# The wide GpSimd work of the state-space groups moved to VectorE

## The chip, the core and the metric

The kernel runs on one core of a Trainium2 chip. The core's engines are TensorE (PE, matrix products), VectorE (DVE), ScalarE (ACT), GpSimd (POOL) and SyncE (SP, which issues most of the DMAs). Each runs its own list of instructions in order; they meet through semaphores. The metric is the time of one execution on the device in microseconds; lower is better.

## What is computed

A two-layer backbone over 512 latent tokens and 256 context tokens, 1024 wide, all in 32-bit floating point. Layer 0 is attention (16 heads in 4 groups). Layer 1, which the change touches, is a bidirectional Mamba-2 scan with 32 heads of 64 columns in 8 groups of 4 heads:

```python
z, xbc, dt = split_cols(u @ w_in, SSM_SPLITS)
xbc = jax.nn.silu(dwconv_centered(xbc, conv_w, conv_b))     # width 3, then x, B, C
...
def step(h, inp):                                           # one chunk of 128 tokens
    CB = jnp.einsum('blgn,bsgn->bgls', Cc, Bc)
    y_diag = jnp.einsum('bgls,blsgr,bsgrp->blgrp', CB, Lm, xg)
    y_off = jnp.einsum('blgn,bgrpn->blgrp', Cc, hg) * jnp.exp(acum)...
    h_new = jnp.exp(acum[:, -1]) * h + jnp.einsum('bsgn,bsgr,bsgrp->bgrpn', Bc, w_end, xg)
...
y = yf + rev(yb_rev) + d_skip[:, None] * xs
y = gated_rms_norm(y, z, norm_w) @ w_out
```

The scan runs forward and backward; context chunks come first and feed the state of the latent ones.

## The kernel before

Products with the accuracy of 32 bits are made of three: each operand is split into a high part (type fp32r, a rounding copy by ScalarE) and a low part (operand minus high part), and `mm3` accumulates high x high, high x low and low x high. So each operand needs a copy by ScalarE and a subtraction by VectorE or GpSimd before TensorE can use it.

The 8 groups run as a hardware loop over the first 7 (`ssd(g, False)` on each engine) and once more without the next group's work (`ssd(7, True)`). In pass g TensorE does, in this order:

- token transposes `tokens(0..2)` of the convolved x and B (L2067), with the z product in between (`z`, weights of tiles 4 and 5 of the group), then `log_decays(0)` and `cb(0)`, the C·B product of the first chunk;
- five state steps i (two context, then latent; forward chunk FWD[i] and backward chunk BWD[i] together): each adds B times weighted x into `ybank[0]`; behind each step stands half a tile of the projection of the next group (`next_part`, L2013);
- four output chunks c: the diagonal products with Mhi/Mlo, then `y_off(c)`, the product of C with the stored states Hhi/Hlo, then half a tile of projection, `cb(c+1)`, `log_decays(c+2)`, the transpose of the normed output of chunk c-1 (L2171) and another half tile.

`cb(c+1)` waits for `s_y_diag_d`, the VectorE sum y2 = diagonal part + xD (L1466), since both use one PSUM bank. `y_off(0)` waits for the last state half.

ScalarE makes the high parts (whi L810, xwhi L920, Hhi L956/L957, Mhi L926), the decays (L915), the middle tap, the tanh of SiLU (L872), squares (L892) and norm (L896). VectorE evacuates PSUM, does the outer taps (L1311, L1313), SiLU (L1324), the low parts xtlo, btlo, xwlo, bflo, Mlo, the decayed states (hdec L1436, hcur L1445) and the gated output (L1477 the sum, L1481 times sz).

GpSimd does per group: `weight_lo` (L1537), the low half of each of six weight tiles of 128 x 1024 for the next group; `weighted` (L1710), x times its decay weight for five steps in two halves of 256; `state_lo` (L1716, L1717), the low half of the states of steps 1 to 4, two of 256; `times_d` (L1702), x times D for four chunks of 256; and `inv_sqrt` (L1533), one column to the power -0.5 for each chunk's norm. Weight tiles of w+0 to w+5 are used by projection tiles 0 to 3 and by z; their buffers whi/wlo are two deep, the raw ones three deep here, and SP loads the next raw tile when `s_weight_lo` says that a slot is free.

Of the kernel before, what the change touches and what calls it, by code (L numbers as in the profile page):

```python
# [16 lines left out]
P = 128  # L17
# [43 lines left out]
def build(nc, io):  # L61
# [984 lines left out]
    def _(dve):  # L1046
# [343 lines left out]
            return ap.rearrange("p d h -> p (d h)")[:, d0 * GH:d1 * GH].unsqueeze(2).broadcast_to([P, (d1 - d0) * GH, n])  # L1390

        dve.wait_ge(s_running_sums, 5)

        def weighted_lo(g, i):
            dve.wait_ge(s_x_weighted_hi, STEPS * g + i + 1)
            V_.tensor_tensor(xwlo[:, i % 2], xw[:, i % 2], f(xwhi[:, i % 2]), ALU.subtract).then_inc(s_x_weighted_lo, 1)  # L1396
# [13 lines left out]
        def cb_lo(g, c):  # L1410
            dve.wait_ge(s_cb_decayed_hi, LT * g + c + 1)
            V_.tensor_tensor(Mlo[:], Mf[:], f(Mhi[:]), ALU.subtract).then_inc(s_cb_decayed_lo, 1)

        def ssd(g, last):
            G = g + 1
            dve.wait_ge(s_triangles, TRI_STEPS + 1)
            if not last:
                group_taps(G)
            V_.tensor_copy(GP[:], TAB[:].rearrange("p r (d h) -> p r d h", d=DIRS)[:, :, :, ds(GH * g, GH)]).then_inc(s_group_columns, 1)
            V_.tensor_copy(gsel[:], eye2[:].rearrange("p (d h) -> p d h", d=DIRS)[:, :, ds(GH * g, GH)]).then_inc(s_group_rows, 1)  # L1420
            dve.wait_ge(s_tokens_hi, g + 1)
            V_.tensor_tensor(xtlo[:], xt[:, CT:TT, :], f(xthi[:]), ALU.subtract).then_inc(s_tokens_lo, 1)
            dve.wait_ge(s_tokens_out, 3 * g + 3)
            V_.tensor_tensor(btlo[:], psT[:, 0:TOK].rearrange("p (t d) -> p t d", t=TT), f(bthi[:]), ALU.subtract).then_inc(s_b_tokens_lo, 1)
            weighted_lo(g, 0)
            weighted_lo(g, 1)
            dve.wait_ge(s_bc_hi, g + 1)
            V_.tensor_tensor(bflo[:, 0, :], U[2][:, CTX:TOK], f(bfhi[:, 0, :]), ALU.subtract)
            V_.tensor_tensor(bflo[:, 1, :], U[3], f(bfhi[:, 1, :]), ALU.subtract).then_inc(s_bc_lo, 1)
            dve.wait_ge(s_z_tanh, g + 1)  # L1430
            V_.scalar_tensor_tensor(sz, thz[:], 1.0, psS[:, :], ALU.add, ALU.mult).then_inc(s_z_silu, 1)
            dve.wait_ge(s_group_columns, g + 1)
            for i in range(STEPS):
                if i:
                    dve.wait_ge(s_state_new, STEPS * g + i)
                    V_.tensor_tensor(by_head(hdec[:], HD), by_head(hcur[:], HD), per_head(GP[:, R_DEC + i], 0, DIRS, HD),  # L1436
                                     ALU.mult).then_inc(s_state_decayed, 1)
                    dve.wait_ge(s_state_decayed, (STEPS - 1) * g + i)
                dve.wait_ge(s_state_added, STEPS * g + i + 1)
                if i == 0:  # L1440
                    V_.tensor_copy(hcur[:], ybank[0]).then_inc(s_state_new, 1)
                else:
                    if i > 1:
                        dve.wait_ge(s_state_lo, LT * g + i - 1)
                    V_.tensor_tensor(hcur[:], hdec[:], ybank[0], ALU.add).then_inc(s_state_new, 1)  # L1445
                if i + 2 < STEPS:
                    weighted_lo(g, i + 2)
                if i == 0:
                    decay_sum(g, 0)
                    cb_times(g, 0)  # L1450
                if i == 2:
                    cb_lo(g, 0)
                if i == 3 and not last:
                    taps_ctx(G, 0)
            if not last:
                taps_lat(G, 0)
                taps_ctx(G, 1)
            dve.wait_ge(s_y1_stored, 16 * g + 16)
            decay_sum(g, 1)
            V_.tensor_copy(gnorm[:], normh[:, ds(2 * g, 2)]).then_inc(s_group_norm_columns, 1)  # L1460
            for c in range(LT):
                n = LT * g + c
# [18 lines left out]
                V_.tensor_tensor(yg, y2, sz[:, c * GW:(c + 1) * GW], ALU.mult).then_inc(s_y_gated1, 1)  # L1481
                if c < LT - 2:
                    decay_sum(g, c + 2)
                variance1(g, c)
                if c == 0 and not last:
                    silu(G, 0)
                if c == 1 and not last:
                    taps_lat(G, 1)
                if c == 2 and not last:
                    silu(G, 1)  # L1490
                    taps_ctx(G, 2)
            if not last:
                taps_lat(G, 2)
                silu(G, 2)
                taps_lat(G, 3)
                silu(G, 3)

        with dve.Fori(0, SSM_GROUPS - 1) as g:
            ssd(g, False)
# [21 lines left out]
    def _(pool):  # L1521
# [138 lines left out]
            return ap.unsqueeze(2).broadcast_to([P, ap.shape[1], n])  # L1660

        def ssd(g, last):
            w = W_SSM + 6 + 6 * g
            G = g + 1
            pool.wait_ge(s_group_columns, g + 1)
            pool.wait_ge(s_tokens_out, 3 * g + 2)
            weighted(g, 0)
            weighted(g, 1)
            if not last:
                weight_lo(w, 1, 0)  # L1670
            weighted(g, 2)
            weighted(g, 3)
            weighted(g, 4)
            if not last:
                weight_lo(w + 1, 0, 1)
            else:
                for c in range(2):
                    weight_lo(W_OUT1 + c, (W_OUT1 + c) % 2, c)
            for i in range(1, STEPS):
                state_lo(g, i)  # L1680
            if not last:
                weight_lo(w + 2, 1, 2)
            for c in range(LT):
                n = LT * g + c
                if c == 0:
                    times_d(g, 0)
                if c < LT - 1:
                    times_d(g, c + 1)
                if c == 1 and not last:
                    weight_lo(w + 3, 0, 0)  # L1690
                if c == 3 and not last:
                    weight_lo(w + 4, 1, 1)
                pool.wait_ge(s_y_variance, n + 1)
                inv_sqrt(yrs[:, 0:1], yvv[:, 0:1], 1, s_y_rstd)
            if not last:
                weight_lo(w + 5, 0, 2)

        def times_d(g, c):

            if c >= 2:  # L1700
                pool.wait_ge(s_y_diag_d, LT * g + c - 1)
            G_.tensor_tensor(by_head(xD[:, c % 2], HD), by_head(xt[:, CT + c, :], HD), per_head(GP[:, R_D, 0, :], HD),  # L1702
                             ALU.mult).then_inc(s_x_d, 1)

        def weighted(g, i):

            if i >= 2:
                pool.wait_ge(s_x_weighted_lo, STEPS * g + i - 1)
            for d, u in ((0, FWD[i]), (1, BWD[i])):
                done = G_.tensor_tensor(by_head(xw[:, i % 2, d * GW:(d + 1) * GW], HD), by_head(xt[:, u, :], HD),  # L1710
                                        per_head(GP[:, R_WE + i, d, :], HD), ALU.mult)
            done.then_inc(s_x_weighted, 1)

        def state_lo(g, i):
            pool.wait_ge(s_state_hi, LT * g + i)
            G_.tensor_tensor(Hlo[:, i - 1, 0, :], hcur[:, 0:GW], f(Hhi[:, i - 1, 0, :]), ALU.subtract)  # L1716
            G_.tensor_tensor(Hlo[:, LT - i, 1, :], hcur[:, GW:2 * GW], f(Hhi[:, LT - i, 1, :]),  # L1717
                             ALU.subtract).then_inc(s_state_lo, 1)

        with pool.Fori(0, SSM_GROUPS - 1) as g:  # L1720
            ssd(g, False)
# [564 lines left out]
```

## Time and profile before

| | |
|---|---|
| median of 3 runs | 1720.91 us (1718.54 to 1722.96) |
| the profiled execution | 1720.79 us, span 1719.5 us |
| TensorE busy | 1442.2 us, 84% |
| VectorE busy | 978.0 us, 57%, 1613 instructions |
| ScalarE busy | 760.5 us, 44% |
| GpSimd busy | 658.0 us, 38%, 449 instructions |
| mean granted clock of TensorE | 0.917 |
| first / last state-space group | start at about 1005 / end at about 1605 us |

The busy time of an engine counts only its own instructions; a wait for a semaphore is idle time. A row of the timeline has, in brackets, the idle time before the instruction and what ended it. Between instructions that overlap in the pipeline the start-to-start distance is shorter than the duration shown.

### The profile page before, as it was taken

To read this page: it belongs to the slowest core of one execution; us is meant where nothing else is said; L and a number is where in the kernel's file an instruction comes from. 1 tells how busy PE (TensorE), PEld (TensorE's weight loads), DVE (VectorE), ACT (ScalarE), POOL (GpSimd) and SP (SyncE) were. 2 spreads that over 40 slices of the span, in tenths; PEclk is the share of its full clock that TensorE was granted. 3 is DMA by queue.
4 is the path that set the end of the run, shared out by engine and by line. 5 is a ranking of instruction groups with operands and counts; after the bars stand their busy time and mean duration, and the time that the engine had idled before them with its cause. 6 is when DMAs were issued, how large, how long until landed. Compare 5 with 4: busy or idle time off the path is not lost.

```text
span 1719.5 us, 23187 instructions
## 1 busy us (share of the span) xinstructions
PE 1442.2 (84%) x8312; PEld 1269.8 (74%) x8312; DVE 978.0 (57%) x1613; ACT 760.5 (44%) x1553; POOL 658.0 (38%) x449
## 2 busy tenths in 40 slices
PE   0477789989999999969995899888988989887797
PEld 0366778888888888867884787877877787876575
DVE  7764465565556565553305666666667676666232
ACT  4433244544444444542315545555545455544331
POOL 5443242424332342321223153535344453544143
PEclk9988888998998899988997899999999999996799
DMA  7332211211121111204502110111111111110441
GB/s 258 123 123 98 74 37 47 86 53 46 46 83 54 46 58 52 75 25 168 181 25 92 40 62 25 61 37 61 37 49 61 37 61 35 51 64 10 157 138 61
DMA packets 37813, 124.39 MB, mean 72 GB/s; under 512 B 5248, under 2 KB 5504, under 8 KB 37760
## 3 DMA queue, kind: packets, MB, share of 16 engines
q1 hardware_dynamic: 33152, 113.20, 19.2%
q10 hardware_dynamic: 4608, 10.49, 1.9%
q8 instruction: 33, 0.54, 0.1%
q14 instruction: 20, 0.16, 0.0%
HBM read 108.99 MB, written 14.68 MB: 72 GB/s over the span
## 4 chain that ended last, share of the span: by engine, by line
PE 45%; DVE 19%; issue 14%; POOL 11%; ACT 9%; DMA 2%; ACTq 0%; DVEq 0%; POOLq 0%; SPq 0%
PE psL L1757 11%; POOL wlo L1537 4%; PE psC L1757 3%; PE psS L1732 3%; DVE Yst L1061 3%; PE psS L1734 3%; PE psS L1733 3%; PE psV L1732 3%; POOL xw L1710 3%; PE psL L2013 2%; PE psV L1734 2%; PE psV L1733 2%; PE psL L1732 2%; PE psL L1733 2%; PE psL L1734 2%
## 5 line engine op out<-in xcount | busy, mean ns | idle before, releaser
L1537 POOL TENSOR_TENSOR wlo<-wraw,whi 128x1024 fp32r<-128x1024 f32 x120 | 295.1, 2461 | 558.3 <-ACT whi L581 316.1
L1757 PE MATMUL psL<-hhi,whi 128*128 128x512 f32 x320 | 133.4, 417 | 0.0
L1757 PE MATMUL psL<-hlo,whi 128*128 128x512 f32 x320 | 131.6, 411 | 0.0
L1757 PE MATMUL psL<-hhi,wlo 128*128 128x512 f32 x320 | 131.1, 410 | 0.0
L1757 PE MATMUL psC<-hhi,whi 128*128 128x256 f32 x320 | 97.7, 305 | 29.0 <-ACT QR L628 21.3
L2013 PE MATMUL psL<-h1hi,whi 128*128 128x512 f32 x256 | 104.5, 408 | 0.0
L1198 DVE TENSOR_TENSOR PTlo<-psT,PThi 128x256 fp32r<-128x256 f32 (+3 forms) x96 | 68.1, 710 | 61.8 <-ACT PThi L710 61.1
L2013 PE MATMUL psL<-h1lo,whi 128*128 128x512 f32 x256 | 102.9, 402 | 0.0
L2013 PE MATMUL psL<-h1hi,wlo 128*128 128x512 f32 x256 | 102.6, 401 | 0.0
L1732 PE MATMUL psV<-PThi,Vhi 128*128 128x256 f32 (+1 forms) x224 | 72.4, 323 | 35.5 <-DVE PTlo L1198 24.5
L710 ACT ACTIVATE PThi<-psT 128x256 fp32r<-128x256 f32 (+3 forms) x96 | 58.7, 611 | 97.2 <-PE psT L1858 95.9
L1575 POOL TENSOR_TENSOR Qlo<-QR,Qhi 128x768 fp32r<-128x768 f32 x16 | 29.4, 1835 | 184.9 <-ACT Qhi L638 184.9
L1601 POOL TENSOR_TENSOR product<-wraw,csilu 128x1024 f32<-128x1024 f32 x32 | 76.4, 2388 | 57.5 <-ACT product L718 57.5
L1757 PE MATMUL psC<-hhi,wlo 128*128 128x256 f32 x320 | 97.1, 304 | 0.0
L1757 PE MATMUL psC<-hlo,whi 128*128 128x256 f32 x320 | 95.7, 299 | 0.0
L1165 DVE TENSOR_REDUCE smax<-psS 128x1 f32<-128x256 f32 (+3 forms) x96 | 68.0, 709 | 45.9 <-PE psS L1734 45.3
L1757 PEld LDWEIGHTS psC<-hhi,whi 128*128 128x128 f32 x320 | 66.5, 208 | 30.9 <-issue 30.7
L581 ACT ACTIVATE whi<-wraw 128x1024 fp32r<-128x1024 f32 x56 | 58.7, 1052 | 62.0 <-PE psV L1734 61.7
L1732 PEld LDWEIGHTS psV<-PThi,Vhi 128*128 128x128 f32 x224 | 49.3, 220 | 41.5 <-DVE PTlo L1198 31.9
L1710 POOL TENSOR_TENSOR xw<-xt,GP 128x256 f32<-128x256 f32 x80 | 60.4, 783 | 41.9 <-DVE xwlo L1396 32.8
L1732 PE MATMUL psS<-whi,h1hi 128*128 128x256 f32 x256 | 74.4, 291 | 0.0
L697 ACT ACTIVATE PR<-psS,nmax,rq 128x768 f32<-128x768 f32 (+1 forms) x48 | 40.8, 849 | 75.5 <-DVE nmax L1173 75.5
(371 smaller groups left out, 4780.1 us busy)
## 6 DMA issues: line engine op xcount, KB each, us to landing
wraw<-in_w_ssm SPq DMA_DIRECT2D x48, 512.0 KB, 3.2
wraw<-in_w_in SPq DMA_DIRECT2D x40, 512.0 KB, 3.9
wraw<-in_w_out SPq DMA_DIRECT2D x32, 512.0 KB, 3.7
wraw<-in_w_ada_late SPq DMA_DIRECT2D x27, 512.0 KB, 3.3
wraw<-in_w_ada SPq DMA_DIRECT2D x16, 512.0 KB, 3.9
X<-in_xc SPq DMA_DIRECT2D x12, 512.0 KB, 8.2
y_spill<-Yst SPq DMA_DIRECT2D x16, 384.0 KB, 2.5
X<-y_spill ACTq DMA_DIRECT2D x16, 384.0 KB, 3.0
```

The costliest lines, as they stand in the source:

```text
L581: A_.activation(whi[:, par], wraw[:, slot], ACT.Copy).then_inc(s_weight_hi, 1)
L710: A_.activation(PThi[:, a // P:TT, (pb % 2) * P:(pb % 2 + 1) * P], psT[:, a:TOK].rearrange("p (t q) -> p t q", q=P), ACT.Copy).then_inc(s_ ...
L1165: V_.reduce_max(smax[:, p], psS[:, a:TOK], AX.X).then_inc(s_score_max, 1)
L1198: V_.tensor_tensor(PTlo[:, a // P:TT, q], psT[:, a:TOK].rearrange("p (t q) -> p t q", q=P), f(PThi[:, a // P:TT, q]), ALU.subtract).then_i ...
L1537: G_.tensor_tensor(wlo[:, par], wraw[:, slot], f(whi[:, par]), ALU.subtract).then_inc(s_weight_lo, 1)
L1601: G_.tensor_tensor(product0[:], wraw[:, 2 + hs % 2].rearrange("p a b -> p (a b)"), csilu[:, v, :], ALU.mult).then_inc(s_modulation_product, 1)
L1710: done = G_.tensor_tensor(by_head(xw[:, i % 2, d * GW:(d + 1) * GW], HD), by_head(xt[:, u, :], HD), per_head(GP[:, R_WE + i, d, :], HD), A ...
L1732: PE_.matmul(out, a_hi, b_hi, start=start, stop=False, skip_group_check=True)
L1733: PE_.matmul(out, a_hi, b_lo, start=False, stop=False, skip_group_check=True)
L1734: return PE_.matmul(out, a_lo, b_hi, start=False, stop=stop, skip_group_check=True)
L1757: last = PE_.matmul(out, a, b, start=i == 0, stop=i == 3 * KT - 1, skip_group_check=True)
L2013: last = PE_.matmul(out, (whi, whi, wlo)[m][:, q2, k, :], (h1hi, h1lo, h1hi)[m][:, k, toks], start=j == 0, stop=j == 3 * KT - 1, skip_grou ...
```

## The change

In the state-space groups VectorE does `weight_lo`, `weighted`, `state_lo` and `times_d`, with the same shapes, buffers and semaphores. GpSimd keeps only the four `inv_sqrt` of each group. The pieces are placed by hand in VectorE's list: weighted(0) and (1) before xtlo; weighted(2) and (3) after the first two xwlo; the weight halves of w+0 before z_silu, of w+1 in state step 2, of w+2 after the taps of tile 1's context, of w+3 in chunk 1, of w+4 in chunk 3, of w+5 at the end; state_lo(i-1) in step i right before hcur is overwritten, the last one after the weight half of w+2; times_d one chunk ahead. The weight halves outside the loop (first group, output projection after the first two chunks) stay on GpSimd. VectorE waits once, before the loop, for the last weight half of the first group.

```diff
         dve.wait_ge(s_running_sums, 5)
+        dve.wait_ge(s_weight_lo, W_SSM + 6)
...
+        def times_d(g, c):
+
+            if c >= 2:
+                dve.wait_ge(s_y_diag_d, LT * g + c - 1)
+            V_.tensor_tensor(by_head(xD[:, c % 2], HD), by_head(xt[:, CT + c, :], HD), heads(GP[:, R_D, 0, :]),
+                             ALU.mult).then_inc(s_x_d, 1)
+
+        def weighted(g, i):
+
+            if i >= 2:
+                dve.wait_ge(s_x_weighted_lo, STEPS * g + i - 1)
+            for d, u in ((0, FWD[i]), (1, BWD[i])):
+                done = V_.tensor_tensor(by_head(xw[:, i % 2, d * GW:(d + 1) * GW], HD), by_head(xt[:, u, :], HD),
+                                        heads(GP[:, R_WE + i, d, :]), ALU.mult)
+            done.then_inc(s_x_weighted, 1)
+
+        def state_lo(g, i):
+            dve.wait_ge(s_state_hi, LT * g + i)
+            V_.tensor_tensor(Hlo[:, i - 1, 0, :], hcur[:, 0:GW], f(Hhi[:, i - 1, 0, :]), ALU.subtract)
+            V_.tensor_tensor(Hlo[:, LT - i, 1, :], hcur[:, GW:2 * GW], f(Hhi[:, LT - i, 1, :]),
+                             ALU.subtract).then_inc(s_state_lo, 1)
+
+        def ssm_weight_lo(w, par, slot):
+
+            dve.wait_ge(s_weight_hi, w + 1)
+            V_.tensor_tensor(wlo[:, par], wraw[:, slot], f(whi[:, par]), ALU.subtract).then_inc(s_weight_lo, 1)
+
         def ssd(g, last):
...
+            dve.wait_ge(s_group_columns, g + 1)
+            dve.wait_ge(s_tokens_out, 3 * g + 2)
+            weighted(g, 0)
+            weighted(g, 1)
             dve.wait_ge(s_tokens_hi, g + 1)
             V_.tensor_tensor(xtlo[:], xt[:, CT:TT, :], f(xthi[:]), ALU.subtract).then_inc(s_tokens_lo, 1)
...
             weighted_lo(g, 0)
             weighted_lo(g, 1)
+            weighted(g, 2)
+            weighted(g, 3)
...
+            if not last:
+                ssm_weight_lo(w, 1, 0)
             dve.wait_ge(s_z_tanh, g + 1)
...
                     if i > 1:
+                        state_lo(g, i - 1)
                         dve.wait_ge(s_state_lo, LT * g + i - 1)
                     V_.tensor_tensor(hcur[:], hdec[:], ybank[0], ALU.add).then_inc(s_state_new, 1)
...
                 if i == 0:
+                    weighted(g, 4)
...
                 if i == 2:
+                    if not last:
+                        ssm_weight_lo(w + 1, 0, 1)
+                    else:
+                        for c in range(2):
+                            ssm_weight_lo(W_OUT1 + c, (W_OUT1 + c) % 2, c)
                     cb_lo(g, 0)
...
             if not last:
                 taps_lat(G, 0)
                 taps_ctx(G, 1)
+                ssm_weight_lo(w + 2, 1, 2)
+            state_lo(g, STEPS - 1)
             dve.wait_ge(s_y1_stored, 16 * g + 16)
             decay_sum(g, 1)
+            times_d(g, 0)
...
                 if c < LT - 2:
                     decay_sum(g, c + 2)
+                if c < LT - 1:
+                    times_d(g, c + 1)
                 variance1(g, c)
...
                 if c == 1 and not last:
                     taps_lat(G, 1)
+                    ssm_weight_lo(w + 3, 0, 0)
                 if c == 2 and not last:
                     silu(G, 1)
                     taps_ctx(G, 2)
+                if c == 3 and not last:
+                    ssm_weight_lo(w + 4, 1, 1)
             if not last:
                 taps_lat(G, 2)
                 silu(G, 2)
                 taps_lat(G, 3)
                 silu(G, 3)
+                ssm_weight_lo(w + 5, 0, 2)
```

GpSimd's `ssd` loses the same calls and is left with the wait for `s_y_variance` and `inv_sqrt` for each chunk.

## Rows read from the trace of the kernel before

**Rows 1.** Page, busy us (share of the span) and instructions of each engine.
```profile
PE 1442.2 (84%) x8312; PEld 1269.8 (74%) x8312; DVE 978.0 (57%) x1613; ACT 760.5 (44%) x1553; POOL 658.0 (38%) x449
```
**Rows 2.** Stretches: busy of PE, PEld, DVE, ACT, POOL; granted clock; DMA share, GB/s.
```profile
1313.00:1390.00 77.00, 68.46 (x434) 60.88 (x433) 51.81 (x79) 40.70 (x93) 35.54 (x33) 0.96 0.14 48
1329.00:1332.00 3.00, 3.00 (x16) 3.00 (x15) 2.82 (x5) 1.58 (x2) 1.41 (x2) 0.50 0.00 0
1356.30:1359.20 2.90, 2.90 (x8) 2.30 (x7) 2.26 (x6) 2.40 (x10) 0.03 (x1) 0.50 0.00 0
```
**Rows 3.** Timeline of TensorE, one group: start, duration, instruction, idle before and releaser.
```profile
1312.72 0.88 PE L2067 MATMUL psT<-ident,X 128*128 128x128 f32 x6 [0.58 <-ACT xt L934]
...
1327.68 0.33 PE L1732 MATMUL psS<-bfhi 128*128 128x128 f32 x1 [3.48 <-DVE X L1431]
...
1348.24 0.47 PE L1732 MATMUL psS<-Hhi,bfhi 128*128 128x512 f32 x1 [0.65 <-POOL Hlo L1717]
...
1354.20 0.33 PE L1732 MATMUL psS<-bfhi 128*128 128x128 f32 x1 [2.27 <-DVE X L1466]
...
1372.39 0.33 PE L1732 MATMUL psS<-bfhi 128*128 128x128 f32 x1 [0.33 <-DVE X L1466]
...
1384.83 0.44 PE L2171 MATMUL psV<-ident,ynm 128*128 128x128 f32 x2 [0.89 <-ACT ynm L896]
...
1389.82 0.87 PE L2067 MATMUL psT<-ident,X 128*128 128x128 f32 x6 [0.58 <-ACT xt L934]
```
**Rows 4.** GpSimd's groups by line, 1000 to 1590 us: busy us, mean ns, idle before.
```profile
L1537 POOL TENSOR_TENSOR wlo<-wraw,whi 128x1024 fp32r<-128x1024 f32 x45 | 115.1, 2558 | 148.9 <-ACT whi L810 148.9
L1710 POOL TENSOR_TENSOR xw<-xt,GP 128x256 f32<-128x256 f32 x80 | 60.4, 783 | 41.9 <-DVE xwlo L1396 32.8 <-ACT xt L934 9.1
L1716 POOL TENSOR_TENSOR Hlo<-hcur,Hhi 128x256 fp32r<-128x256 f32 x32 | 30.8, 962 | 47.6 <-ACT Hhi L957 47.6
...
L1702 POOL TENSOR_TENSOR xD<-xt,GP 128x256 f32<-128x256 f32 x31 | 18.6, 611 | 0.0
```
**Rows 5.** VectorE's groups by line and shape, the same stretch and columns.
```profile
L1396 DVE TENSOR_TENSOR xwlo<-xw,xwhi 128x512 fp32r<-128x512 f32 x40 | 52.9, 1340 | 0.0
...
L1445 DVE TENSOR_TENSOR hcur<-hdec,psS 128x512 f32<-128x512 f32 x32 | 22.0, 688 | 19.4 <-POOL Hlo L1717 18.1 <-PE psS L1734 0.7
L1401 DVE TENSOR_TENSOR Wm<-X 128x512 f32<-128x512 f32 x31 | 21.3, 688 | 10.6 <-ACT X L915 10.5
...
L1477 DVE TENSOR_TENSOR X<-X 128x256 f32<-128x256 f32 x30 | 12.6, 420 | 0.2
...
L1422 DVE TENSOR_TENSOR xtlo<-xt,xthi 128x1024 fp32r<-128x1024 f32 x8 | 9.8, 1225 | 37.2 <-ACT xthi L936 37.2
...
L1428 DVE TENSOR_TENSOR bflo<-X,bfhi 128x512 fp32r<-128x512 f32 x8 | 8.8, 1096 | 0.0
```
**Rows 6.** Timeline of VectorE, the same group; the last row is of the last group.
```profile
1320.97 3.48 DVE L1396 TENSOR_TENSOR xwlo<-xw,xwhi 128x512 fp32r<-128x512 f32 x2
...
1376.61 0.95 DVE L1324 SCALAR_TENSOR_TENSOR X<-CTH,X 128x768 f32<-128x768 f32 x1
...
1380.35 2.52 DVE L1481 TENSOR_TENSOR X<-X 128x256 f32<-128x256 f32 x1
...
1551.61 1.28 DVE L1396 TENSOR_TENSOR xwlo<-xw,xwhi 128x512 fp32r<-128x512 f32 x2
```
**Rows 7.** Timeline of GpSimd, the same group.
```profile
1376.77 1.19 POOL L1533 TENSOR_TENSOR yrs<-yvv,half 128x1 f32<-128x1 f32 x1 [3.77 <-DVE yvv L1383]
1380.20 2.39 POOL L1537 TENSOR_TENSOR wlo<-wraw,whi 128x1024 fp32r<-128x1024 f32 x1 [2.24 <-ACT whi L810]
```
**Rows 8.** Timeline of ScalarE, the same group.
```profile
1349.63 1.04 ACT L810 ACTIVATE whi<-wraw 128x1024 fp32r<-128x1024 f32 x1
```
**Rows 9.** Timeline of the last group: GpSimd, then TensorE.
```profile
1560.44 5.58 POOL L1537 TENSOR_TENSOR wlo<-wraw,whi 128x1024 fp32r<-128x1024 f32 x2
...
1578.06 0.77 PE L1732 MATMUL psS<-Hhi,bfhi 128*128 128x512 f32 x1 [1.28 <-POOL Hlo L1717]
```

More of the change, by code:

```diff
@@ L1412, in cb_lo, with heads @@
             V_.tensor_tensor(Mlo[:], Mf[:], f(Mhi[:]), ALU.subtract).then_inc(s_cb_decayed_lo, 1)
+        def heads(ap):
+            return ap.unsqueeze(2).broadcast_to([P, GH, HD])
+        def times_d(g, c):
[18 more added lines that the diff above has]
+            V_.tensor_tensor(wlo[:, par], wraw[:, slot], f(whi[:, par]), ALU.subtract).then_inc(s_weight_lo, 1)
         def ssd(g, last):
             G = g + 1
+            w = W_SSM + 6 + 6 * g
             dve.wait_ge(s_triangles, TRI_STEPS + 1)
@@ L1448, in ssd @@
                 if i == 0:
+                    weighted(g, 4)
+                if i == 0:
                     decay_sum(g, 0)
@@ L1662, in ssd @@
         def ssd(g, last):
[L1663 to L1682, printed above, removed]
             for c in range(LT):
                 n = LT * g + c
[L1685 to L1692, printed above, removed]
                 pool.wait_ge(s_y_variance, n + 1)
                 inv_sqrt(yrs[:, 0:1], yvv[:, 0:1], 1, s_y_rstd)
[L1695 to L1718, printed above, removed]
         with pool.Fori(0, SSM_GROUPS - 1) as g:
```

## The prediction

> **What bounds the kernel now.** I read the busy line of the page first, then the table of stretches, then, for one whole group of the loop, the idle gaps of TensorE in the timeline, and only then who ends them. TensorE is busy for 84% of the span, VectorE 57%, ScalarE 44%, GpSimd 38% [rows 1]. The change touches only the eight state-space groups, about 615 of 1719.5 us. One group runs from one second token transpose (1312.72) to the next (1389.82), 77.1 us [rows 3], with TensorE busy 68.5, VectorE 51.8 and GpSimd 35.5 us of 77 [rows 2]. So no engine but TensorE is near full, and the time that can be won or lost lies in TensorE's gaps: 3.48 us before the first C·B product cb(0), 0.65 before the first off-diagonal product y_off(0), 2.27 before cb(1), 0.33 before cb(3), 0.89 before the last output transpose, 0.58 before the token transpose of the next group [rows 3], 8.2 us in all. To them comes a loss of clock: behind the first and the third gap the granted clock is 0.50, that is 1.2 GHz in place of 2.4, for about 3 us each [rows 2], some 1.5 us of work lost each time.
>
> GpSimd stands behind one gap by name (Hlo, 0.65) and behind that of 2.27 through xD: times_d(0) was queued behind a weight half of 2.4 us. It also stands behind the slowest VectorE rows. The product L1481, 256 wide, took 2.52 us at 1380.35, where its neighbour of the same width takes 0.42 [rows 5, 6]; GpSimd's weight half ran from 1380.20 to 1382.59 [rows 7]. The two xwlo took 3.48 us beside GpSimd and 1.28 in the last group, where GpSimd began only behind them [rows 6]; their mean is 1340 ns, that of an equally wide one 688 [rows 5]. I read this as exclusion: a VectorE instruction with two SBUF inputs and a GpSimd one do not run at once. It works the other way too: a one-column power took 1.19 us, ending 0.40 after a VectorE product beside it [rows 6, 7].
>
> **What moves, and its price.** Per group GpSimd loses 6 weight halves (2558 ns), 10 halves of weighted inputs (783), 8 of state (962 for the first of each two) and 4 skip products (611) [rows 4]. VectorE gets the same 28 instructions. Its price for them: 1024 wide 1.22 us alone, 512 wide 0.69, 256 wide 0.42 [rows 5]; in a row the second of two costs 0.09 less (1.28 for two of 0.69 [rows 6]), so I take 1.15 and 0.35. That the weighted inputs read one operand by broadcast isn't in a VectorE row of that width; I bound it by the plain 256 wide ones, 0.35 to 0.42. Sum: 6 x 1.15 + 22 x 0.35 = 14.6 us, at most 16.6 by the prices of instructions alone. Exclusion gives back about 9 us: 2.2 at the xwlo pair, 1.4 at a third one, 2.1 at L1481, 1.3 at the last SiLU, 0.9 at the two bflo (1096 against 600 [rows 5]), 0.8 at hdec, 0.3 at Mlo. VectorE then has 51.8 - 9 + 14.6 = 57 of 77 us: no throughput bound. What counts is its order, since each moved piece now stands in one queue with work that TensorE waits for. Five places:
>
> 1. Before cb(0). From xtlo on VectorE is the last to finish. It loses 2.2 (xwlo) and 0.9 (bflo) and gains four weighted halves (1.4) and a weight half (1.15) ahead of z_silu: 0.5 us earlier. The gap goes from 3.48 to 3.0. weighted(0) and (1) go into VectorE's idle time before xtlo and cost nothing; if that cover went, 1.4.
>
> 2. The state loop. The waits for GpSimd's Hlo before hcur go (18.1 us in eight groups, 2.3 each [rows 5]). VectorE gets weighted(4), a weight half and three state halves of two (0.7 + 1.15 + 2.1). TensorE is packed with the next group's projection here, so the loop's faster chain buys it nothing; hcur of the last step comes 2.3 us earlier (0.5 of place 1, 2.5 of exclusion and 2.3 of waits against 4.0 of moved work, the rest from VectorE's idle time), but ScalarE must first do the decays, so its next copies come 2.2 earlier. The two new waits on VectorE's own results cost 0.1 each.
>
> 3. y_off(0) and cb(1): here the change hurts and heals at once. The last state half, on which y_off(0) waits, is now behind taps_lat(0), taps_ctx(1) and the weight half w+2 in VectorE's queue, and the last waits for ScalarE's whi (1349.63, 1.04 long [rows 8]). With that one 2.2 us earlier: 1347.45 + 1.05 + 0.1 + 1.15 + 0.7 = 1350.45 against 1348.2 now. The gap of 0.65 grows to about 3.5 (TensorE itself comes 0.7 earlier). But xD now takes 0.35 us right after it, so the gap of 2.27 before cb(1) is gone: y_off and the half projection behind it take 3.5 us, cb(1) starts at 1354.0 against 1354.20 [rows 3]. The low clock falls one half projection sooner and costs the same. Result -0.2.
>
> 4. cb(3). The weight half w+3 (1.15) is put between taps_lat(1) and the sum y2(2), on which cb(3) waits (0.33 now, so no slack): -0.3 carried over + 1.15 = 0.8 later.
>
> 5. The end of the group. L1481 sheds 2.1 us and the wait before the last transpose shortens, but the weight half w+4 is put before taps_lat(2), and the chain from there is serial: taps, tanh, taps, tanh, token copy by ScalarE, token transpose (its wait of 0.58 now names that copy [rows 3]). The variance before it comes 0.5 earlier, the half costs 1.15: the next transpose is 0.6 us late. The power for the last rstd waits behind that half as in [rows 6, 7], 1.6 in place of 0.55; the transpose behind it comes 0.4 late, inside the same 0.6. The weight half w+5 still ends ahead of its use by z. Weight loads on SP wait for these halves, but each slot has tens of us until its next use.
>
> The places are links of one chain, not to be added up: the period is what the last shows, +0.6 us, seven times: +4.2. In the last group there are no projections to cover anything, and GpSimd's two weight halves of 5.58 us stand in the state chain [rows 9]. On VectorE they are 2.3 us, behind hcur(2). Step by step: cb(0) 0.6 late (four weighted halves, little exclusion to shed), hcur(2) 3 early, of which two weight halves and the decays on ScalarE take back all but hcur(4) 1.2 and y_off(0) 2.2 us early (1578.06 now [rows 9]). After it TensorE, at 1.2 GHz, is the bound, and 2.2 stays. The new wait ahead of the loop is for a GpSimd half that ends while VectorE still does the last SiLU: nothing. Sum: 1720.8 (the profiled run's own time; span 1719.5) + 4.2 - 2.2 = 1722.8; the median of before is 1720.9, so 1723.
>
> One rule of the Trainium skill speaks against the change. VectorE: DVE Perf Modes, section "The DRAIN you can't avoid", says that the next operation doesn't start until the pipe has emptied. The pair above contradicts it in part (1.28, not 2 x 0.69 [rows 6]). By the rule the 28 instructions would cost 0.07 to 0.09 us more each, some 0.5 us of it on the path per group: 1726 in place of 1723.
>
> **The rivals.**
> (a) Clock lost once more. The new gaps are 3.0, 3.5, 1.5 (cb(3)) and 1.2 us (token transpose). Today gaps of 3.48 and 2.27 are each followed by a low stretch [rows 2, 3]; if each group gets one more, it costs 1.5 us: 7 x 1.5 = 10.5, so 1733. It decides from half of the groups on. Against it: two gaps become smaller.
> (b) Clock kept. If the 3.0 us before cb(0), or the single gap in place of two around y_off(0), is short enough for 2.4 GHz to stay, 1.5 us per group come back: 1723 - 10.5 = 1712. For it: fewer gaps; against: 2.27 us was enough to lose it.
> (c) Queueing is dearer than by hand: the chains of places 3 to 5 pass VectorE a dozen times, and each hand-over that finds a moved half in front costs up to 1.15. Two more per group: 7 x 2.3 = 16, so 1739.
> (d) Exclusion counts for more: if ScalarE and VectorE chains at the end of the group win the whole 2.1 us of L1481 and the weight half w+4 finds a gap, the next transpose comes 0.9 us early and not 0.6 late: 1720.8 - 6.3 - 2.2 = 1712.
>
> **How the numbers follow.** Chances: the forecast, near even, 0.42; (a) 0.22; (c) 0.13; (b) and (d) 0.23 together. The likeliest case has 1718 to 1728 for itself (0.5 us per group either way and the last group's 2.2 between 0 and 4). For 8 in 10 I go to 1711 below and to 1737 above. A measurement of this kernel tells from no change what is over 0.3%, 5.2 us: faster (below 1715.7) 0.22, slower (above 1726.1) 0.36, same 0.42.
>
> **What would show it.** Right: VectorE's L1481 back to 0.42 and xwlo to 0.69; the gap before y_off(0) some 3.5 us, named after Hlo on VectorE, and none before cb(1); cb(3) waiting 1.5; a token transpose some 1.2; a period of 77.7; VectorE busy 57 to 59 of 77. Wrong: if y_off(0) waits over 5 us or a group has three low stretches, it is slower; if the period is below 76.5, the weight halves found gaps that I filled.

## The result, and the profile after

The changed kernel takes 1737.38 us (median; 1726.25 to 1739.76), the kernel before beside it 1719.93 (1711.08 to 1725.3): a ratio of 1.0094 [1.0068, 1.012], slower by 0.9%, some 16 to 17 us, and the interval leaves out 1. The profiled execution took 1728.3 us, 9 below that median, and came to the first group 7.7 us earlier than the profiled one of before (the second token transpose of the first group starts at 997.01 against 1004.67), by work that the change doesn't touch: up to 990 us TensorE's granted clock is 0.93 there and 0.92 in the profiled run of before. So the loop is read by its own length.

The page of the kernel after, its first part and the first line of the chain:

```profile
span 1726.8 us, 23160 instructions
...
PE 1433.3 (83%) x8312; PEld 1264.0 (73%) x8312; DVE 1019.5 (59%) x1833; ACT 760.0 (44%) x1553; POOL 417.9 (24%) x229
...
PE 54%; DVE 21%; ACT 9%; issue 9%; POOL 3%; DMA 3%; ACTq 0%; DVEq 0%; SPq 0%; POOLq 0%
```

Against [rows 1], GpSimd gave up 240 us of work and 220 instructions, and VectorE took 220 instructions for only 41.5 us more: 189 ns for each, less than half of what even the shortest of them lasts. The rest is exclusion that went away. In the groups of VectorE by line, 1000 to 1590 us (busy us, mean ns, then idle before), all moved kinds and the xwlo beside them:

```profile
L1443 DVE TENSOR_TENSOR wlo<-wraw,whi 128x1024 fp32r<-128x1024 f32 x44 | 53.6, 1219 | 6.6 <-ACT whi L810 6.6
L1430 DVE TENSOR_TENSOR xw<-xt,GP 128x256 f32<-128x256 f32 x77 | 27.9, 419 | 2.5 <-ACT xt L934 2.2
L1397 DVE TENSOR_TENSOR xwlo<-xw,xwhi 128x512 fp32r<-128x512 f32 x40 | 26.7, 685 | 0.0
...
L1436 DVE TENSOR_TENSOR Hlo<-hcur,Hhi 128x256 fp32r<-128x256 f32 x32 | 13.6, 424 | 8.1 <-DVE hdec L1476 5.1 <-PE psS L1739 2.0 <-ACT Hhi L957 0.8
...
L1422 DVE TENSOR_TENSOR xD<-xt,GP 128x256 f32<-128x256 f32 x29 | 12.1, 417 | 0.0
L1466 DVE TENSOR_TENSOR bflo<-X,bfhi 128x512 fp32r<-128x512 f32 x8 | 5.5, 684 | 0.0
```

xwlo fell from 1340 to 685 ns and bflo from 1096 to 684 [rows 5]. The prices by instruction were right, and the kernel is slower all the same. The stretches, columns as in [rows 2] (one group, then the two parts of it with a low clock):

```profile
1314.00:1394.00 80.00, 69.27 (x432) 62.05 (x432) 57.11 (x106) 40.20 (x93) 4.43 (x4) 0.94 0.14 46
1352.50:1359.00 6.50, 5.66 (x13) 4.47 (x14) 2.78 (x8) 0.00 (x0) 0.00 (x0) 0.50 0.24 81
1328.60:1331.60 3.00, 3.00 (x15) 3.00 (x15) 0.92 (x2) 0.91 (x2) 0.00 (x0) 0.50 0.97 321
```

In the kernel before, the 0.50 stretches of [rows 2] are those of one group. From the second group on, three of six groups have these two of 3.4 us, and the other three have a single one of 6.8 behind cb(0) and none behind cb(1). The fourth group of before:

```profile
1250.40:1257.10 6.70, 5.86 (x27) 5.87 (x28) 4.22 (x6) 1.58 (x2) 2.72 (x5) 0.50 0.23 93
1257.20:1312.00 54.80, 50.37 (x312) 43.75 (x311) 37.15 (x61) 29.67 (x74) 23.19 (x21) 1.00 0.11 38
```

So each of these six groups of before has 6.8 us of low clock. In the changed kernel five of the six have 10.2 and one has 6.8.

The changed kernel's group of 1314 to 1394 in TensorE's timeline, which answers to [rows 3]:

```profile
1314.01 0.87 PE L2072 MATMUL psT<-ident,X 128*128 128x128 f32 x6 [0.76 <-ACT xt L934]
...
1328.40 0.35 PE L1737 MATMUL psS<-bfhi 128*128 128x128 f32 x1 [2.92 <-DVE X L1471]
...
1353.34 0.77 PE L1737 MATMUL psS<-Hhi,bfhi 128*128 128x512 f32 x1 [4.34 <-DVE Hlo L1437]
...
1377.28 0.33 PE L1737 MATMUL psS<-bfhi 128*128 128x128 f32 x1 [1.48 <-DVE X L1517]
...
1389.29 0.44 PE L2176 MATMUL psV<-ident,ynm 128*128 128x128 f32 x2 [0.65 <-ACT ynm L896]
...
1394.46 0.88 PE L2072 MATMUL psT<-ident,X 128*128 128x128 f32 x6 [0.70 <-ACT xt L934]
```

cb(0) waits a little less, cb(1) no more at all, cb(3) 1.48; and y_off(0) waits 4.34 us where it waited 0.65. It is the same in every group. TensorE's waits from 1010 to 1560 us (us in total, times, longest):

```profile
PE psS L1737 <- DVE Hlo L1437: 30.4, 7, 4.3
PE psS L1737 <- DVE X L1471: 20.5, 7, 2.9
PE psS L1737 <- DVE X L1517: 10.3, 7, 1.5
PE psV L2176 <- ACT ynm L896: 4.5, 7, 0.7
PE psT L2072 <- ACT xt L934: 4.3, 6, 0.8
```

The period (second token transpose to the next, mean of six from the second group on) is (1552.46 - 1077.42) / 6 = 79.17 us, against (1543.38 - 1082.73) / 6 = 76.77 before: +2.40. The first group grew by 2.35. From the last group's token transpose to its last output transpose it took 60.69 against 61.76, -1.1. That is 7 x 2.4 - 1.1 = +15.7 us. It agrees with the two medians (+17.5); the 7.7 of before the loop explain why the single profiled run shows half of it. From the second token transpose of the first group to the end it is 714.8 us before and 729.8 after. Who ends the 4.34 us is in VectorE's timeline (start, duration, instruction, idle before and releaser):

```profile
1343.81 0.68 DVE L1476 TENSOR_TENSOR hdec<-hcur,GP 128x512 f32<-128x512 f32 x1
1344.97 0.43 DVE L1436 TENSOR_TENSOR Hlo<-hcur,Hhi 128x256 fp32r<-128x256 f32 x1 [0.48 <-DVE hdec L1476]
1345.31 0.42 DVE L1437 TENSOR_TENSOR Hlo<-hcur,Hhi 128x256 fp32r<-128x256 f32 x1
1345.77 0.69 DVE L1486 TENSOR_TENSOR hcur<-hdec,psS 128x512 f32<-128x512 f32 x1
1347.91 0.75 DVE L1311 SCALAR_TENSOR_TENSOR X<-psL,gtap,X 128x511 f32<-128x511 f32 x1 [1.46 <-ACT X L864]
...
1351.30 1.22 DVE L1443 TENSOR_TENSOR wlo<-wraw,whi 128x1024 fp32r<-128x1024 f32 x1 [0.95 <-ACT whi L810]
1352.44 0.42 DVE L1436 TENSOR_TENSOR Hlo<-hcur,Hhi 128x256 fp32r<-128x256 f32 x1
1352.78 0.42 DVE L1437 TENSOR_TENSOR Hlo<-hcur,Hhi 128x256 fp32r<-128x256 f32 x1
...
1360.17 0.69 DVE L1408 TENSOR_TENSOR Mf<-Wm,psS 128x512 f32<-128x512 f32 x1 [4.48 <-PE psS L1739]
```

The last state is whole at 1346.46, its high half (L956 and L957, by ScalarE) at 1347.2. The low half needs 0.76 us of VectorE and is done at 1353.20: it stood behind four taps, idle time of 1.46, and a weight half that itself waited 0.95 for ScalarE. The later row is cb(1)'s price: Mf waits for the C·B product, which comes at 1360 although nothing stands before it but TensorE at half the clock.

### The profile page after: what moved, and what is told of

Same layout as the page of the kernel before. It is cut to its first block, busy times and chain, and to the rows that moved or that the text cites. A ratio compares the mean times of both kernels' runs of the same rounds, so it can differ in the third digit from the quotient of the medians.

```text
span 1726.8 us, 23160 instructions
## 1 busy us (share of the span) xinstructions
PE 1433.3 (83%) x8312; PEld 1264.0 (73%) x8312; DVE 1019.5 (59%) x1833; ACT 760.0 (44%) x1553; POOL 417.9 (24%) x229
## 4 chain that ended last, share of the span: by engine, by line
PE 54%; DVE 21%; ACT 9%; issue 9%; POOL 3%; DMA 3%; ACTq 0%; DVEq 0%; SPq 0%; POOLq 0%
PE psL L1762 11%; PE psL L2018 8%; PE psS L1737 5%; PE psS L1739 4%; PE psS L1738 4%; PE psC L1762 3%; DMA Y1raw<-y_spill 3%; DVE Yst L1061 3%; PE psV L1737 3%; PE psV L1739 2%; PE psV L1738 2%; PE psC L2018 2%; PE psT L1863 2%; DVE smax L1165 1%; DVE PTlo L1198 1%
## 5 line engine op out<-in xcount | busy, mean ns | idle before, releaser
L1594 POOL TENSOR_TENSOR wlo<-wraw,whi 128x1024 fp32r<-128x1024 f32 x76 | 183.1, 2410 | 407.5 <-ACT whi L581 310.9
L1590 POOL TENSOR_TENSOR yrs<-yvv,half 128x1 f32<-128x1 f32 x32 | 33.3, 1040 | 581.8 <-DVE yvv L1383 581.8
L1737 PEld LDWEIGHTS psV<-PThi,Vhi 128*128 128x128 f32 x224 | 48.9, 218 | 41.5 <-DVE PTlo L1198 32.1
```

The source lines that it names most:

```text
L1594: G_.tensor_tensor(wlo[:, par], wraw[:, slot], f(whi[:, par]), ALU.subtract).then_inc(s_weight_lo, 1)
L1737: PE_.matmul(out, a_hi, b_hi, start=start, stop=False, skip_group_check=True)
```

## The experiments

All ratios are against the kernel before, run beside each; periods are from the second token transpose of the second group to that of the last, over six. Four theories met: **place** (one piece stands at a wrong place in VectorE's queue), **clock** (what counts is where 2.4 GHz is lost), **queue** (VectorE has become too full, so that each moved piece costs), and **weights or small pieces** (one of the two kinds should have stayed on GpSimd). In the expectations A is the clock, B and D are the queue (B at the end of the group, D for each moved piece), and C is the place; runs 6 and 7 test the last one.

**1. The last state half first.**

```diff
+            state_lo(g, STEPS - 1)
             if not last:
                 taps_lat(G, 0)
                 taps_ctx(G, 1)
                 ssm_weight_lo(w + 2, 1, 2)
-            state_lo(g, STEPS - 1)
```

> The changed kernel with one call moved: the last state half (state_lo of step 4) stands ahead of the taps of tiles 0 and 1 and of the weight half w+2. Theory A (lost clock: the one gap of 4.3 us before y_off(0) brings a third low-clock stretch per group, 7 x 1.5 = 10 us): the gap before y_off(0) falls to under 0.5 us, a gap of about 1.5 us appears before cb(1) (xD still stands behind the weight half), at most two low stretches per group, 1722 to 1727. Theory B (queueing on VectorE at the end of the group costs the excess, the gap before y_off(0) is harmless): 1733 to 1738, period still 79.

Measured 1705.75 us, 0.9917 [0.9891, 0.9942]; period 75.08. The gaps came as expected under A, but both times on record were missed, A's by 16 us: moving the piece gave more than the clock. One call moved ahead of three others took some 31 us off the changed kernel and made it faster than before. TensorE's waits in the same stretch:

```profile
PE psS L1737 <- DVE X L1471: 22.3, 8, 2.9
PE psS L1737 <- DVE X L1517: 20.6, 14, 1.5
```

Hlo on VectorE is no longer among the waits; cb(1) now waits 1.47 beside cb(3), so the idle time shrinks by 4.34 - 1.47 = 2.9 per group. The period fell by 4.1. The other 1.2 I put down to the clock, without a run that separates it: only one stretch of 6.8 us at 0.50 is left in each group, where the changed kernel has one of 3.4 behind cb(0) and mostly one of 6.8 behind y_off(0).

**2. The skip product and the decay sum ahead of the weight half as well.**

```diff
+            state_lo(g, STEPS - 1)
             if not last:
                 taps_lat(G, 0)
                 taps_ctx(G, 1)
-                ssm_weight_lo(w + 2, 1, 2)
-            state_lo(g, STEPS - 1)
             dve.wait_ge(s_y1_stored, 16 * g + 16)
             decay_sum(g, 1)
             times_d(g, 0)
+            if not last:
+                ssm_weight_lo(w + 2, 1, 2)
```

> As the last, and decay_sum(1) and times_d(0) also stand ahead of the weight half w+2. Theory A: no gap over 0.5 us before y_off(0) or cb(1), one or two low stretches per group, period 75 to 76 in place of 79.2, time 1708 to 1715. Theory B: 1730 to 1738.

Measured 1698.81 us, 0.9871 [0.9846, 0.9896]; period 73.55, another 1.5 less, and 9 us under the shortest time expected. cb(1) waits 0.48 in place of 1.47, which is 1.0 of the 1.5; the low clock in a group fell from 6.8 to 3.4 us as well, and how much of the rest is due to that was not measured.

**3. The clock held up through the two long gaps.** In the changed kernel TensorE gets products that nobody reads: 18 ahead of the wait before cb(0), 28 ahead of the wait of y_off(0), not in the last group.

```diff
+            def filler(n):
+                for _ in range(n):
+                    PE_.matmul(psV[:, 256:512], identr[:], negr[:, :, :].rearrange("p d x -> p (d x)"), start=True,
+                               stop=True, skip_group_check=True)
...
+            if not last_group:
+                filler(18)
...
+                if c == 0 and not last_group:
+                    filler(28)
```

> The changed kernel with idle gaps of TensorE filled: 18 products of 256 columns that nobody reads before cb(0) (2.2 us of the 2.9) and 28 before y_off(0) (3.3 us of the 4.3), in the first seven groups. No waits are changed, so VectorE's queue is as in the changed kernel. Theory A: granted clock 1.0 through the loop, no low stretches there, three times 1.5 us per group gained less what lies behind VectorE anyway: 1706 to 1718. Theory B: no gain, 1734 to 1738.

Measured 1719.34 us, 0.9994 [0.9979, 1.0008]: 17 us faster than the changed kernel, level with before, and 1.3 above the range of theory A. The fillers last 2.37 and 3.60 us, and behind them TensorE still waits 0.73 and 0.92 us, so they delay nothing. The whole loop, columns as in [rows 2], in this kernel:

```profile
1082.00:1543.00 461.00, 423.26 (x2867) 383.21 (x2866) 344.75 (x634) 243.52 (x559) 26.61 (x24) 1.00 0.14 48
```

and without the fillers:

```profile
1082.00:1543.00 461.00, 398.73 (x2508) 358.13 (x2507) 335.99 (x618) 236.83 (x545) 25.12 (x23) 0.94 0.13 44
```

The period is 76.91, so the low clock costs the changed kernel 79.17 - 76.91 = 2.26 us per group. It is less than half of the 10.2 us at 0.50, since TensorE, once it is faster behind cb(0), waits for VectorE at the second state step, in every group:

```profile
1331.77 0.36 PE L1737 MATMUL psS<-xwhi,bthi 128*128 128x256 f32 x1 [1.47 <-DVE hcur L1486]
```

**4. The same in the kernel before**: filler(18) ahead of cb(0), filler(14) ahead of the wait of cb(1).

> The kernel before with idle gaps of TensorE filled: 18 products of 256 columns that nobody reads before cb(0) and 14 before cb(1), in the first seven groups; no wait is changed. It gives the period of the kernel before without low clock, to set beside the 76.9 us of the changed kernel with its gaps filled. If the lost clock explains the change's excess alone (theory A), this period is about 76.3, 0.6 under the other, as the step-by-step sum had it, and the time is 1715 to 1719. If the order on VectorE costs more than that sum (theory B), it is under 75.5 and the time is under 1712.

Measured 1709.48 us, 0.9947 [0.9926, 0.9967]; clock 1.00 through the loop, period 75.49. So the low clock cost the kernel before 1.3 us per group, and at full clock the two orders differ by 76.91 - 75.49 = 1.42. The 2.4 us splits: **1.4 is order, 1.0 is clock.** The condition of theory B (a period under 75.5, a time under 1712) is met, if only just: the order costs more than the 0.6 of my sum. Where it does is seen by setting one group of run 3 beside one of run 4, both at full clock. Last hcur, y_off(0), cb(1) and cb(3) of run 3, whose second token transpose starts at 1310.99:

```profile
1341.92 0.69 DVE L1486 TENSOR_TENSOR hcur<-hdec,psS 128x512 f32<-128x512 f32 x1
...
1349.50 0.47 PE L1737 MATMUL psS<-Hhi,bfhi 128*128 128x512 f32 x1 [0.92 <-DVE Hlo L1437]
...
1353.05 0.22 PE L1737 MATMUL psS<-bfhi 128*128 128x128 f32 x1
...
1370.72 0.33 PE L1737 MATMUL psS<-bfhi 128*128 128x128 f32 x1 [1.48 <-DVE X L1517]
```

The same of run 4, whose second token transpose starts at 1309.22:

```profile
1341.59 0.69 DVE L1445 TENSOR_TENSOR hcur<-hdec,psS 128x512 f32<-128x512 f32 x1 [1.43 <-POOL Hlo L1717]
...
1344.67 0.47 PE L1732 MATMUL psS<-Hhi,bfhi 128*128 128x512 f32 x1 [0.66 <-POOL Hlo L1717]
...
1350.65 0.33 PE L1732 MATMUL psS<-bfhi 128*128 128x128 f32 x1 [0.60 <-DVE X L1466]
...
1367.31 0.33 PE L1732 MATMUL psS<-bfhi 128*128 128x128 f32 x1 [0.34 <-DVE X L1466]
```

**5. Two weight halves earlier.** w+3 goes ahead of variance1 in chunk 1, w+4 behind taps_lat(2); otherwise as changed.

```diff
+                if c == 1 and not last:
+                    ssm_weight_lo(w + 3, 0, 0)
                 variance1(g, c)
...
                     taps_lat(G, 1)
-                    ssm_weight_lo(w + 3, 0, 0)
...
-                if c == 3 and not last:
-                    ssm_weight_lo(w + 4, 1, 1)
             if not last:
                 taps_lat(G, 2)
+                ssm_weight_lo(w + 4, 1, 1)
```

> The changed kernel with two weight halves moved: w+3 ahead of the variance of chunk 1 (VectorE waits 1.5 us there), w+4 behind taps_lat(2). The gap before y_off(0) stays 4.3. Theory A: cb(3) waits 0.5 in place of 1.47, the token transpose comes up to 1 us earlier, three low stretches stay: 1728 to 1732. Theory B: the excess was here: 1720 to 1725.

Measured 1730.64 us, 1.0049 [1.0031, 1.0067]; period 78.48. cb(3) waits 0.53 in place of 1.48, but a new wait of 1.10 appears before the first token transpose, for the weight half w+4:

```profile
PE psT L2072 <- DVE wlo L1443: 7.7, 7, 1.1
```

TensorE checks that tile ahead of the transposes, which don't need it. The low clock grew too, to 6.8 us behind cb(0) and 6.8 behind y_off(0) in every group. So part of the gain went into a wait that comes from where the check stands and part into the clock; the run doesn't say how much into each.

**6. Only the weight halves stay on GpSimd**, in their order of before; the 22 small pieces are on VectorE as changed.

```diff
-            if not last:
-                ssm_weight_lo(w, 1, 0)
...
+            w = W_SSM + 6 + 6 * g
+            pool.wait_ge(s_group_columns, g + 1)
+            if not last:
+                weight_lo(w, 1, 0)
+                weight_lo(w + 1, 0, 1)
+                weight_lo(w + 2, 1, 2)
```

> Half of the change: weighted inputs, state halves and skip products on VectorE as in the changed kernel, all weight halves back on GpSimd at their old places. The last state half then stands behind two pairs of taps, not behind a weight half. Theory C (the loss is the place of one state half behind one weight half): gap before y_off(0) 1.5 to 2.5, L1481 again near 0.9 on average by exclusion, 1708 to 1718. Theory D (every piece moved to VectorE costs a bit): between before and after, 1722 to 1730.

Measured 1743.39 us, 1.0144 [1.0119, 1.017], the slowest of all, period 80.27. Both times expected were missed, by 13 us and more; only the gap before y_off(0), 2.17, came as theory C had it. GpSimd's timeline, then VectorE's in the same stretch:

```profile
1345.45 2.42 POOL L1582 TENSOR_TENSOR wlo<-wraw,whi 128x1024 fp32r<-128x1024 f32 x1 [8.34 <-ACT whi L810]
...
1366.66 2.50 POOL L1582 TENSOR_TENSOR wlo<-wraw,whi 128x1024 fp32r<-128x1024 f32 x1 [18.79 <-ACT whi L810]
```

```profile
1345.18 2.97 DVE L1430 TENSOR_TENSOR xw<-xt,GP 128x256 f32<-128x256 f32 x2
...
1366.86 2.59 DVE L1422 TENSOR_TENSOR xD<-xt,GP 128x256 f32<-128x256 f32 x1
```

In these rows a weight half shuts VectorE's product out for its whole 2.4 us: a pair of 0.76 becomes 2.97, and an xD of 0.42 becomes 2.59. On VectorE these pieces are on TensorE's path; the gap before cb(0) is 3.99 and one of 2.67 stands before a state product. A small piece that waits on GpSimd had slack here; on VectorE it had none.

**7. Only the weight halves moved** to VectorE, at the places of the change; the small pieces stay on GpSimd as before.

> The other half: the weight halves on VectorE as in the changed kernel, weighted inputs, state halves and skip products left on GpSimd. The last state half is made by GpSimd beside VectorE's taps and weight half. Theory C: gap before y_off(0) under 1.5, none or 0.5 before cb(1), 1700 to 1712. Theory D: between before and after, 1722 to 1732.

Measured 1704.46 us, 0.9921 [0.9893, 0.9948]; period 75.1. TensorE's waits:

```profile
PE psS L1736 <- DVE X L1440: 21.2, 8, 2.8
PE psS L1736 <- DVE X L1481: 17.9, 14, 1.5
...
PE psS L1736 <- POOL Hlo L1721: 2.6, 7, 0.4
```

The state half runs on GpSimd beside VectorE's queue and is 0.36 late in place of 4.34. This is what theory C expected, and as fast as run 1: the six long pieces bring the gain, and moving the 22 small ones too adds nothing in run 1's order and loses in that of the change. The runs that follow move all 28; none has the small pieces on GpSimd in their better order, so whether they are worth moving there is open.

**8. Runs 2 and 5 together**, and TensorE's check of the tile of w+4 behind the first token transposes.

```diff
+            tokens(0)
             tile_ready(W_SSM + 4 + 6 * g)
-            tokens(0)
```

> The changed kernel with four calls moved: last state half ahead of the taps, decay_sum(1) and times_d(0) ahead of the weight half w+2, w+3 ahead of the variance of chunk 1, w+4 behind taps_lat(2), and TensorE's wait for tile w+4 behind tokens(0) in place of ahead of it. Against 1698.8 with the first two moves: cb(3) waits 0.5 in place of 1.47 and the token transpose comes up to 0.6 earlier, 1 to 1.5 us per group: 1688 to 1693 under theory C.

Measured 1686.05 us, 0.9798 [0.9775, 0.9821]; period 71.80, 2 us under the time expected. cb(1) and cb(3) wait 0.47 and 0.53, the token transpose 0.48.

**9. The changed kernel once more**, beside runs 10 to 12.

> The changed kernel itself once more, beside the three others of this set: 1726 to 1740, ratio 1.005 to 1.012; low clock 7 to 14 us per group.

Measured 1736.46 us, 1.0087 [1.007, 1.0104]; period 79.20. From the second token transpose of the first group to the end its profiled run takes 729.8 us, as that of the result did, though it took 7 us longer: the whole difference lies ahead of the first group, where its clock is 0.92 up to 990 us and not 0.93.

**10. The state halves beside TensorE's product.** In the changed kernel `state_lo(i - 1)` is issued behind VectorE's wait for the state product of step i. The row of 1344.97 above shows it: 0.48 us idle behind hdec, although its inputs were there (the high half since 1343.73); the product waited for ends at 1344.88.

```diff
+                if i > 1:
+                    state_lo(g, i - 1)
                 dve.wait_ge(s_state_added, STEPS * g + i + 1)
...
-                        state_lo(g, i - 1)
```

> The changed kernel with the state halves of steps 1 to 3 issued ahead of VectorE's wait for the step's product (s_state_added) and not behind it. The sum of the prediction had them run beside that product. Theory C' (the state halves behind the wait make the last hcur 0.5 to 0.9 us late in each group, and y_off(0) with it): hcur of step 4 comes 0.5 us earlier after cb(0), gap before y_off(0) 3.8 in place of 4.34, period 78.6, 4 us less than the changed kernel beside it. If the product was there already: no difference.

Measured 1734.28 us, 1.0074 [1.0058, 1.0091]; period 78.63, 0.6 less than run 9, and the gap before y_off(0) is 3.91:

```profile
1358.96 0.77 PE L1738 MATMUL psS<-Hhi,bfhi 128*128 128x512 f32 x1 [3.91 <-DVE Hlo L1437]
```

The period and the gap are near what was expected (78.6, 3.8), the time fell by 2.2 us and not by 4. The intervals of runs 9 and 10 overlap; the gap and the period tell them apart, the times alone do not. The low clock is the same in both (10.2 us in five of six groups, 6.8 in one), so the 0.6 is order.

**11. Runs 8 and 10 together.**

> The four moves that gave 1686 and the last one together. The last state half is no longer behind a weight half here, so an earlier hcur should only shorten TensorE's waits in the state steps (1.51 us for hcur of step 1 is not touched by it): 1680 to 1686.

Measured 1679.73 us, 0.9769 [0.9752, 0.9785]. The period is 71.67, only 0.13 below run 8; the rest of the 6 us between the two medians isn't in the loop's periods. Of the 7.2 us between the two profiled spans 4.3 lie ahead of the first group (its second token transpose is at 1006.79 and at 1002.49), which neither run changes, 1.1 in the first seven groups and 1.8 behind them. So most of it can't be credited to the edit.

**12. The same with filler(18) ahead of cb(0).**

> As the last, with 18 products that nobody reads before cb(0) in seven groups. The gap of 2.9 us there is the last long one. If it alone still brings low clock (6.8 us in five of seven groups in the trace of the kernel that gave 1686), then no low clock in the loop and 3 to 9 us less: 1675 to 1681. If VectorE's chain is the bound behind cb(0), no gain.

Measured 1674.94 us, 0.9734 [0.9719, 0.9749], the fastest, with no low clock in the first seven groups; period (1495.54 - 1071.33) / 6 = 70.70. VectorE now does all 28 pieces in 70.7 us, with the exact computation of the change. TensorE in this kernel:

```profile
1354.07 0.88 PE L2074 MATMUL psT<-ident,X 128*128 128x128 f32 x6 [0.48 <-ACT xt L934]
...
1368.45 0.33 PE L1739 MATMUL psS<-bfhi 128*128 128x128 f32 x1 [0.73 <-DVE X L1471]
```

## Why the prediction was right and wrong

The median lies at the upper end of the range, 0.4 us above its 1737. The likeliest case, even at 1723, did not come; slower did, which had a chance of 0.36.

- **The prices of the moved work: right.** 1.22, 0.69 and 0.42 us, two of 512 wide in 1.28, four weighted halves in 1.43 where the sum took 1.4; VectorE busy 57.1 of 80 us, forecast 57. Reading exclusion out of rows 2.52 and 3.48 long held in full, and run 6 shows it from the other side. VectorE's throughput bounds nothing: run 12 has the same work in a period 8.5 us shorter. My rival (c), a dearer order, holds for a third of its price: 0.8 us per group more than the sum (places 2 and 3 below), not 2.3.
- **Place 1: right.** 2.92 for a forecast of 3.0.
- **Place 2: mis-sized, and with it place 3.** I put the last hcur 2.3 us earlier and let the new waits cost 0.1 each. At full clock (run 3 against run 4, means of six groups, times after the second token transpose) it comes 1.45 earlier. My terms with a price gave 1.3 (0.5 + 2.5 + 2.3 - 4.0); the rest, 1.0 "from VectorE's idle time", had none, and it is the term that failed. I didn't see that the state halves stand behind the wait for TensorE's product, so that 0.76 us that could lie beside the product comes after it: run 10 has the last hcur 0.5 earlier than run 9, the gap before y_off(0) 0.43 shorter and the period 0.6. What took the other 0.3 or 0.4 of the 0.85 is not known. The surplus goes down the chain unchanged:

| | forecast | run 3 minus run 4 |
|---|---|---|
| cb(0) | -0.5 | 14.40 - 14.96 = -0.56 |
| last hcur | -2.3 | 30.92 - 32.37 = -1.45 |
| y_off(0) | +2.2 | 38.50 - 35.45 = +3.05 |
| cb(1) | -0.2 | 42.05 - 41.43 = +0.62 |
| cb(3) | +0.8 | 59.72 - 58.06 = +1.66 |
| next token transpose | +0.6 | 76.91 - 75.49 = +1.42 |

- **Place 3: the mechanism was right, its price not.** The gap before y_off(0) has the cause that was named, and 4.34 for 3.5, mostly because ScalarE's whi came 1.7 us earlier and not 2.2 (it ends 36.7 after the token transpose against 38.4, means of six groups). The gap before cb(1) went as forecast. The failed step is "the low clock falls one half projection sooner and costs the same", and with it cb(1) at its old time: it starts 44.35 us after the token transpose and not at some 41.7, against 41.93 before, so the whole 2.4 us stands there already. The low clock lasts 6.8 us behind y_off(0) in most groups, beside 3.4 behind cb(0); the kernel before had 6.8 in all. That its two gaps each cost 3.4 us is true of the group that I read and of every other one; in the groups between them all 6.8 lay behind cb(0). The low time in a group went from 6.8 to mostly 10.2 us; runs 3 and 4 price it at 2.26 and 1.3 us, so +1.0. This is rival (a), with 1.0 in place of 1.5 per group.
- **Places 4 and 5.** cb(3) waits 1.48, forecast 1.5. The token transpose waits 0.76 and, one group on, 0.70; the forecast was 1.2: the half w+4 cost less there than the sum had it. Since the places are links of one chain, the sum of the order was +0.6 per group; runs 3 and 4 give +1.42. By the table the difference of 0.8 is there at y_off(0) and at cb(1) already, and what follows behind cb(1) came as forecast.
- **The last group: too good.** -2.2 forecast, -1.1 measured; y_off(0) comes 33.36 us after the token transpose against 34.68, so 1.3 earlier and not 2.2.
- **Together:** forecast 7 x 0.6 - 2.2 = +2.0; measured 7 x 2.4 - 1.1 = +15.7. Per group 2.4 is 0.6 of the forecast, 0.8 of the late hcur and 1.0 of the clock. That the median came only 0.4 above the range is the width of the range, which was made for such rivals, and not the sum. (The eight groups last some 604 us in the trace of before and not 615; nothing rests on it.)
- **The rule of the Trainium skill** (VectorE: DVE Perf Modes, "The DRAIN you can't avoid": the next operation starts only when the pipe is empty) does not bear out here: the two bflo behind each other start 0.60 us apart and last 0.68 each. The same section adds that some next operations do start earlier, which I left out. The loss came from waits of the order and from the clock, not from it.

A rule that the rows support is in the Trainium skill's GPSIMD Engine Reference, "1. Specifications": GpSimd shares its interfaces to SBUF with VectorE and contends with instructions that have two SBUF inputs. Run 6 gives it a size: a full wait for the end of GpSimd's instruction (0.42 us became 2.59).

What I should have drawn from my own numbers: the sum said that y_off(0) would wait 3.5 us for a piece of 0.7 us that stands behind a piece of 1.15 that nobody waits for. A gap that grows fivefold on the engine that bounds the kernel is no even trade for the loss of a gap of 2.27 next to it, once the clock behind it is a term of its own. I left the clock's cost to a rival, with half of the groups as its threshold, and the same trace already showed both low stretches right behind gaps.

Single runs of the changed kernel spread from 1726 to 1740. The short ones have a mean granted clock of 0.915 to 0.919 and the long ones 0.911 to 0.914. For the two that were profiled, 1728.3 here and 1735.79 in run 9, the stretch that differs is the one ahead of the first group (997.01 against 1004.16). Why the clock differs there is open.

## What to carry to other kernels

When work moves to another in-order engine, the sum of its durations says little: place each piece by who waits for it, and put short pieces that the bounding engine waits for ahead of long ones, and ahead of any wait that they don't need. Move the long pieces first, since as long as they run on GpSimd they shut out VectorE's products with two SBUF inputs; here, moving the short ones and leaving the long was the worst of the four divisions (none, all, long, short). Count the clock behind each new gap as a term of the sum.

## What the runs showed of the hardware that I had not expected

- The exclusion between GpSimd and VectorE's products with two SBUF inputs is so complete that moving 240 us of GpSimd work cost VectorE only 41.5 us of busy time, and that it decides which division of the work is good: long pieces moved and small ones left 0.9921 (run 7), small ones moved and long ones left 1.0144 (run 6).
- In the changed kernel a gap of 2.9 us on TensorE was mostly followed by 3.4 us at 1.2 GHz, one of 4.3 mostly by 6.8. The gap alone doesn't settle it: the same 2.9 before cb(0) was followed by 6.8 us in every group of run 1, by 3.4 in most of run 2 and by none in two of the first seven groups of run 8. Products that nobody reads, 2.37 us of them in the gap before cb(0) and more in the second, keep 2.4 GHz through the first seven groups. That alone was worth 0.5% in the kernel before (run 4) and 1% in the changed one (run 3), for no change of the order.
- The gain of the clock is smaller than half of the low stretches: 10.2 us at half speed cost 2.26 us per group and not 5.1. A part of it turns into a wait for VectorE: the second state step waits 1.47 us at full clock (run 3) and 0.82 in the group shown of the changed kernel.
